# Letting the matmuls of a float32r transformer walk their 512 tokens in runs, alternating between the two halves

## The chip, the cores and the metric

One NeuronCore of a Trainium2 chip runs the whole program. The metric is the device time of one execution in microseconds; lower is better. The engines are TensorE (PE in the profile; its weight loads are PEld), VectorE (DVE), ScalarE (ACT), GpSimd (POOL) and the DMA queues that SyncE (SP) issues.

## What is computed

Two stacked blocks over one sequence of 512 tokens of width 1024, in float32. The first block has two layers: stick-breaking attention with 16 heads and a gated feed-forward of width 2816, then a layer of dilated attention and another feed-forward. The second block has a short and a long depthwise convolution with gates, a mixing product and a third feed-forward. Nearly all arithmetic is in products of the form

```
h = h + o @ w_o_a[layer]
h = h + _swiglu(_rmsnorm(h, norm_ffn[layer]), w_gate[layer], w_up[layer], w_down[layer])
```

where the left factor has 512 rows (tokens) and the weights are 1024 or 2816 wide.

## The kernel before

Activations lie transposed: the 128 partitions hold channels, the free dimension holds the 512 tokens, and eight such tiles (index k) make 1024 channels. Every float32 operand is split into a high and a low part of type float32r (`xh`, `xl` for one activation, `yh`, `yl` and `x2h`, `x2l` for others; `wh`, `wl` for the weights, `fwh`, `fwl` for a spare pair of weight buffers), and a product is the sum of three: high by high, high weight by low activation, low weight by high activation. The function `product` (line 1509) does that for one 128-wide block of outputs: for each k it waits until the weights and the activation tile are there and issues three matmuls (lines 1524 to 1526) of 128 by 128 weights with 512 tokens. All 24 of them (18 where only six k are left) add up in one PSUM bank of 512 float32: `G[0]` or `G[1]` in turn by the index s, or another bank that is passed as `bank`.

Weights come in a stream of 512 KB tiles (DMA on SP); ScalarE makes the high part (line 375), VectorE or GpSimd the low part (lines 806 and 1448). A "unit" u is one pair of such tiles, s = 0 and s = 1. Other engines empty the banks while TensorE fills the other one; they are ordered by counting semaphores alone, and TensorE issues its work in the order written in its own program. That order is the list at lines 1752 to 1788, and it falls into four stretches that matter here:

- `attention(0)`, `output(0)`, `ffn(0)`: 0 to about 616 us.
- `attention(1)`, `output(1)`, `ffn(1)` and a `joint` unit: about 616 to 1230 us.
- from `wide_square(Z[4], ...)` and `first_unit(U_CONF, ...)` at line 1760 to the `joint` unit at line 1783 (convolutions, gates and the mixing product): about 1230 to 1675 us.
- from `first_unit(U_FFN[2], ...)` at line 1784 to the end (third feed-forward): about 1675 to 2051 us.

The units `joint` (line 1552) and `first_unit` (line 1560) work on 256 tokens at a time (`HALVES`), so that the norm of the first 256 tokens can start early; their matmuls have 256 columns. By the loop bounds the numbers of product matmuls in the four stretches are 2352, 2316, 1824 and 1500 of 512 columns and 0, 72, 192 and 168 of 256 columns: 7992 and 432 in all.

TensorE also does work that is not in `product`: scores (line 1629), transposes (1648, 1675), the weighting of values (1666), masks (1610) and sums over the partitions by a matrix of ones (1539, 1541, 1693, 1712, 1735, 1771, 1776), which have plain float32 operands. All operands of TensorE that the trace shows, in `product` and elsewhere, take their columns one after another.

Of the kernel before, what the change touches and what calls it, by code (L numbers as in the profile page):

```python
# [47 lines left out]
U_WO = (12, 62)  # L48
U_FFN = (16, 66, 140)
U_CONF, U_SHORT, U_GA, U_GB, U_CO, U_OUT = 100, 108, 120, 128, 132, 136  # L50

ADA_TILES = PARTS[0] + KD + PARTS[1]
ROWS = 4
# [58 lines left out]
def wait(eng, sem, value):  # L112

    if isinstance(value, int) and value <= 0:
        return
    eng.wait_ge(sem, value)
# [18 lines left out]
def build_program(nc, x_t, const_d, vec_d, stream, ada_w, c_row, out_t):  # L135
    with ExitStack() as ctx:
# [1369 lines left out]

        @block.tensor
        def _(eng):
            def product(u, s, src_h, src_l, ready, before, kt=KD, ks=None, bank=None, half=None, at=None, first=False,
                        done=used):  # L1510

                cols = slice(0, SEQ) if half is None else HALVES[half]
                total = (G[s] if bank is None else bank)[:, cols if at is None else HALVES[at]]
                hi, lo = (fwh[s], fwl[s]) if first else (wh[s], wl[s])
                for k in (range(kt) if ks is None else ks):
                    if k == 0:
                        eng.wait_ge(w_lo, 2 * u + s + 1)
                        if bank is None:
                            wait(eng, evac[s], u)
                    if ready is mod_lo:  # L1520
                        eng.wait_ge(ready[k % 2], before // 2 + k // 2 + 1)
                    else:
                        eng.wait_ge(ready, before + k + 1)
                    eng.matmul(total, hi[:, k, :], src_h[:, k, cols], start=k == 0, stop=False)  # L1524
                    eng.matmul(total, hi[:, k, :], src_l[:, k, cols], start=False, stop=False)  # L1525
                    mm = eng.matmul(total, lo[:, k, :], src_h[:, k, cols], start=False, stop=k == kt - 1)  # L1526
                    if k == kt - 1 and done is not None:
                        mm.then_inc(done, 1)

            def steps(u0, pairs, src_h, src_l, ready, before, kt=KD):  # L1530
                with eng.Fori(u0, u0 + pairs) as u:
                    for s in range(2):
                        product(u, s, src_h, src_l, ready, before, kt)

            def wide_half(out, half, added, count, total, last, ready, value):

                cols = HALVES[half]
                eng.wait_ge(added, count)
                eng.matmul(out[:, cols], ones, total[:, cols], start=True, stop=False)
                eng.wait_ge(ready, value)  # L1540
                eng.matmul(out[:, cols], ones, last[:, cols], start=False, stop=True).then_inc(wide, 1)

            def wide_square(out, half, joint, rnd):

                ready = (sq_ready, KD * (rnd + 1)) if half else (half_sq, 3 * joint + 2)
                wide_half(out, half, half_added, 2 * joint + half + 1, ssum, sq[1], *ready)

            def wide_second(out, half):

                wide_half(out, half, sq2_added, KD + half + 1, ssum2, tmp[1], sq2_ready, KD + 2 * half)  # L1550

            def joint(u, src_h, src_l, ready, before, kt, first_sum):

                for s in range(2):
                    product(u, s, src_h, src_l, ready, before, kt, half=0, done=half_used)
                product(u, 0, src_h, src_l, ready, before, kt, bank=LATE[0], half=1, at=0)
                first_sum()
                product(u, 1, src_h, src_l, ready, before, kt, bank=LATE[1], half=1, at=0)

            def first_unit(u, src_h, src_l, before, sums):  # L1560

                for half in range(2):
                    for k in range(KD):
                        for s in range(2):
                            product(u, s, src_h, src_l, mod_lo, before + KD * half, ks=[k], half=half, first=True,
                                    done=used if half else None)
                        if half == 0 and k in sums:
                            sums[k]()

            def second_unit(u, src_h, src_l, before):  # L1570

                product(u, 0, src_h, src_l, mod_lo, before, bank=O)
                product(u, 1, src_h, src_l, mod_lo, before)
# [151 lines left out]
            def ffn(which, src_h, src_l, hid_h, hid_l, x_before, count=None, ready=x_lo):  # L1725
                u, f = U_FFN[which], FT * which
                for part, nt in enumerate(PARTS):

                    if part == 0 and which == 2:
                        second_unit(u + 1, src_h, src_l, x_before)  # L1730
                        steps(u + 2, nt - 2, src_h, src_l, ready, x_before)
                    elif part == 0:
                        product(u, 0, src_h, src_l, ready, x_before)
                        eng.wait_ge(sq_added, count)
                        eng.matmul(O[:, :], ones, ssum[:, :], start=True, stop=True).then_inc(wide, 1)
                        product(u, 1, src_h, src_l, ready, x_before)
                        steps(u + 1, nt - 1, src_h, src_l, ready, x_before)
                    else:
                        steps(u, nt, src_h, src_l, ready, x_before)
                    u += nt  # L1740
                    steps(u, KD // 2 - (which > 0 and part == 2), hid_h, hid_l, a_lo, f, nt)
                    u, f = u + KD // 2, f + nt

            def output(layer):

                for s in range(2):
                    product(U_WO[layer], s, yh, yl, o_lo, PAIRS * layer, ks=[KD - 1])
                for s, ks in enumerate((range(7, KD), range(KD))):
                    product(U_WO[layer] + 1, s, yh, yl, o_lo, PAIRS * layer, ks=ks, bank=Z[s], first=True)
                steps(U_WO[layer] + 2, 2, yh, yl, o_lo, PAIRS * layer)  # L1750

            attention(0)
            output(0)
            ffn(0, xh, xl, yh, yl, KD, KD * (Q_FFN0 + 1))
            attention(1)
            output(1)
            ffn(1, xh, xl, yh, yl, 3 * KD, KD * (Q_FFN1 + 1))
            joint(U_CONF - 1, yh, yl, a_lo, 2 * FT - PARTS[2], PARTS[2], lambda: wide_second(O, 0))
            eng.wait_ge(half_evac, 2 * J_MIX + 1)
            wide_square(Z[4], 0, J_MIX, Q_FIN)  # L1760
            first_unit(U_CONF, xh, xl, 0, {3: lambda: wide_second(O, 1), 5: lambda: wide_square(Z[4], 1, J_MIX, Q_FIN)})
# [19 lines left out]
            steps(U_CO, 4, yh, yl, u_lo, 0)  # L1781
            steps(U_OUT, 3, xh, xl, mix_lo, 0)
            joint(U_FFN[2] - 1, xh, xl, mix_lo, 0, KD, lambda: wide_square(O, 0, J_FFN, Q_FFN2))
            first_unit(U_FFN[2], yh, yl, 2 * KD, {3: lambda: wide_square(O, 1, J_FFN, Q_FFN2)})
            ffn(2, yh, yl, xh, xl, 3 * KD, ready=mod_lo)
            joint(U_END - 1, xh, xl, a_lo, 3 * FT - PARTS[2], PARTS[2], lambda: wide_square(O, 0, J_OUT, Q_OUT))
# [69 lines left out]
```

## Time and profile before

| what | value |
|---|---|
| median of the two runs | 2050.78 us (2050.72 to 2050.85) |
| span of the profiled execution, its own time | 2050.8 us |
| TensorE matmul, busy | 2016.6 us (98%) |
| VectorE, ScalarE, GpSimd, busy | 1066.4, 798.3, 629.0 us |
| granted TensorE clock, mean | 0.997 |

The profiled execution is one execution, and its span (first to last instruction) lies between the two timed runs, so nothing has to be added around it. A matmul's listed duration reaches from its start to the modelled end of its flow through the array, and matmuls overlap; so the rate of TensorE is read from the distance between the starts of neighbours and not from the durations.

### The profile page before, as it was taken

The numbers are of one execution on the slowest core, as the hardware profiler recorded it, in microseconds if no ns is written. First come the engines' busy times: TensorE is split into PE (matmuls) and PEld (weight loads), VectorE is DVE, ScalarE is ACT, GpSimd is POOL, SyncE is SP. The second block draws the span as 40 slices with busy tenths as digits, with TensorE's granted clock in tenths as the row PEclk, the third lists the DMA queues.
The fourth block names the chain that finished last, engine by engine and source line by source line (L and its number), as shares of the span: only waits on it lengthen the run. The fifth ranks groups of instructions, "written<-read, shape, count | busy, mean of one in ns | idle before, by whom it ended". The sixth has DMA issues, their size and how long they took to land.

```text
span 2050.8 us, 28727 instructions
## 1 busy us (share of the span) xinstructions
PE 2016.6 (98%) x9556; PEld 1645.1 (80%) x9556; DVE 1066.4 (52%) x1445; ACT 798.3 (39%) x1182; POOL 629.0 (31%) x416
## 2 busy tenths in 40 slices
PE   7999999999999999999999999999999999999997
PEld 5777788888887777788888888888888888888886
DVE  6666644343465666544343456699855552332324
ACT  5545443342253444454332354222227352222224
POOL 1111255341134333246341254444444031001013
PEclk9999999999999999999999999999999999999999
DMA  4122244443234344244443332233323323333333
GB/s 155 62 72 82 83 143 166 162 144 102 92 112 93 82 84 111 77 140 174 151 146 99 95 123 73 94 101 92 102 92 93 102 83 99 95 95 100 92 102 103
DMA packets 64036, 218.80 MB, mean 107 GB/s; under 512 B 7792, under 2 KB 9968, under 8 KB 63856
## 3 DMA queue, kind: packets, MB, share of 16 engines
q1 hardware_dynamic: 60912, 213.96, 32.8%
q0 software_dynamic: 3072, 4.20, 1.6%
q8 instruction: 27, 0.44, 0.1%
q14 instruction: 25, 0.20, 0.0%
HBM read 211.83 MB, written 2.10 MB: 104 GB/s over the span
## 4 chain that ended last, share of the span: by engine, by line
PE 92%; DVE 3%; issue 2%; ACT 1%; POOL 1%; DMA 1%; DVEq 0%; SPq 0%; ACTq 0%; POOLq 0%
PE G L1524 28%; PE G L1526 28%; PE G L1525 28%; PE Z L1648 2%; PE O L1666 2%; PE Z L1629 2%; PE Z L1524 1%; PE Z L1526 1%; PE Z L1525 1%; DVE ez L940 0%; DVE sp L923 0%; DMA raw<-stream 0%; DVE Z L1053 0%; PE O L1675 0%; DMA qkv<-tmp 0%
## 5 line engine op out<-in xcount | busy, mean ns | idle before, releaser
L375 ACT ACTIVATE wh<-raw 128x1024 fp32r<-128x1024 f32 x338 | 358.5, 1061 | 970.0 <-PE G L1526 957.5
L1524 PE MATMUL G<-xh,wh 128*128 128x512 f32 (+1 forms) x1616 | 634.0, 392 | 10.3 <-DVE xl L835 9.5
L1525 PE MATMUL G<-xl,wh 128*128 128x512 f32 (+1 forms) x1616 | 626.9, 388 | 0.0
L1526 PE MATMUL G<-xh,wl 128*128 128x512 f32 (+1 forms) x1616 | 626.9, 388 | 0.0
L806 DVE TENSOR_TENSOR wl<-raw,wh 128x1024 fp32r<-128x1024 f32 x277 | 385.5, 1392 | 180.8 <-ACT wh L375 177.6
L1524 PEld LDWEIGHTS G<-xh,wh 128*128 128x128 f32 x1616 | 304.0, 188 | 82.8 <-issue 15.0
L1524 PE MATMUL G<-yh,wh 128*128 128x512 f32 x904 | 352.1, 389 | 3.8 <-POOL yl L1420 2.1
L1526 PEld LDWEIGHTS G<-xh,wl 128*128 128x128 f32 x1616 | 303.9, 188 | 63.3
L1525 PEld LDWEIGHTS G<-xl,wh 128*128 128x128 f32 x1616 | 304.2, 188 | 61.6 <-issue 1.0
L1526 PE MATMUL G<-yh,wl 128*128 128x512 f32 x904 | 350.6, 388 | 0.0
L1525 PE MATMUL G<-yl,wh 128*128 128x512 f32 x904 | 350.5, 388 | 0.0
L1448 POOL TENSOR_TENSOR wl<-raw,wh 128x1024 fp32r<-128x1024 f32 x63 | 152.9, 2427 | 190.8 <-ACT wh L375 190.8
L1524 PEld LDWEIGHTS G<-yh,wh 128*128 128x128 f32 x904 | 169.7, 188 | 41.2 <-POOL yl L1420 3.5
L1526 PEld LDWEIGHTS G<-yh,wl 128*128 128x128 f32 x904 | 169.7, 188 | 35.0
L1525 PEld LDWEIGHTS G<-yl,wh 128*128 128x128 f32 x904 | 169.8, 188 | 34.6 <-issue 0.2
L1418 POOL TENSOR_TENSOR af<-si,us 128x512 f32<-128x512 f32 x44 | 57.7, 1311 | 336.7 <-DVE us L1026 336.7
L1100 DVE SCALAR_TENSOR_TENSOR Z<-cin,vec,Z 128x512 f32<-128x512 f32 x224 | 151.7, 747 | 0.0
L1405 POOL TENSOR_TENSOR araw<-araw,cs 128x1024 f32<-128x1024 f32 x48 | 121.0, 2527 | 32.1 <-DMA araw<-ada_w 27.8
L1314 POOL TENSOR_TENSOR ssum<-ssum,sq 128x512 f32<-128x512 f32 x42 | 62.5, 1489 | 197.8 <-ACT sq L389 197.8
L1424 POOL TENSOR_TENSOR xl<-csb,xh 128x512 f32 x22 | 35.5, 1613 | 284.3 <-ACT xh L589 284.3
L844 DVE TENSOR_TENSOR h<-G,h 128x512 f32 (+1 forms) x58 | 40.1, 691 | 142.3 <-PE G L1526 142.3
L1026 DVE TENSOR_TENSOR us<-G,rstd 128x512 f32<-128x512 f32 x44 | 30.4, 691 | 128.2 <-PE G L1526 128.2
(245 smaller groups left out, 1970.5 us busy)
## 6 DMA issues: line engine op xcount, KB each, us to landing
raw<-stream SPq DMA_DIRECT2D x340, 512.0 KB, 3.5
araw<-ada_w SPq DMA_DIRECT2D x48, 512.0 KB, 4.3
fraw<-stream SPq DMA_DIRECT2D x8, 512.0 KB, 4.7
qkv<-tmp POOLq DMA_DIRECT2D x64, 64.0 KB, 4.0
h<-x_t SPq DMA_DIRECT2D x8, 256.0 KB, 6.8
out_t<-h SPq DMA_DIRECT2D x16, 128.0 KB, 1.8
con<-const_d SPq DMA_DIRECT2D x1, 1344.0 KB, 10.3
cs<-c_row SPq DMA_DIRECT2D x1, 512.0 KB, 4.2
```

What stands on the lines that cost most here:

```text
L375: eng.activation(wh[s][:, :, :], raw[s][:, :, :], ACT.Copy).then_inc(w_hi, 1)
L806: eng.tensor_tensor(wl[s][:, :, :], raw[s][:, :, :], f32(wh[s][:, :, :]), ALU.subtract).then_inc(w_lo, 1)
L1100: eng.scalar_tensor_tensor(tile(acc, t) if k == CONF_K - 2 else total, window, weight, total, ALU.mult, ALU.add).then_inc(tap_d, 1)
L1314: eng.tensor_tensor(ssum[:, :], ssum[:, :], sq[s][:, :], ALU.add).then_inc(sq_added, 1)
L1405: eng.tensor_tensor(araw[s][:, :], araw[s][:, :], cs[:, :], ALU.mult).then_inc(ada_times, 1)
L1418: eng.tensor_tensor(af[:, :], si[:, :], us[:, :], ALU.mult).then_inc(a_raw, 1)
L1448: eng.tensor_tensor(wl[s][:, :, :], raw[s][:, :, :], f32(wh[s][:, :, :]), ALU.subtract).then_inc(w_lo, 1)
L1524: eng.matmul(total, hi[:, k, :], src_h[:, k, cols], start=k == 0, stop=False)
L1525: eng.matmul(total, hi[:, k, :], src_l[:, k, cols], start=False, stop=False)
L1526: mm = eng.matmul(total, lo[:, k, :], src_h[:, k, cols], start=False, stop=k == kt - 1)
L1629: mm = eng.matmul(Z[c][:, o:o + w], st[x][rows, blk], mv[y][rows, cols], start=first, stop=False, skip_group_check=True)
L1648: mm = eng.transpose(Z[c][:, o + BLK * (q - b):o + BLK * (q - b) + BLK], ez[:, cq, at:at + BLK], ident)
```

## The change

The tokens of every matmul in `product` are read in another order, and its bank is written in the same order. The token range of n columns (512, or 256 in the half units) is cut into two halves, and the walk takes a run of b columns from the first half, then the run at the same place of the second half, then the next run of the first half, and so on. The access pattern has two levels more than before: runs (a), halves (two), columns in a run (b). The run length is 16 in the first stretch, 64 in the second, 4 in the third and 128 in the fourth. The columns of the token operand and of the bank are permuted alike, so each sum lands where it landed before. Nothing else is changed: the instructions, their number, their order and their waits stay.

```diff
+RUNS = (16, 64, 4, 128)
...
+            run = [RUNS[0]]
+
             def product(u, s, src_h, src_l, ready, before, kt=KD, ks=None, bank=None, half=None, at=None, first=False,
                         done=used):
...
+                def apart(tokens):
+                    return tokens.rearrange("p (two a b) -> p a two b", two=2, b=min(run[0], tokens.shape[-1] // 2))
...
-                    eng.matmul(total, hi[:, k, :], src_h[:, k, cols], start=k == 0, stop=False)
-                    eng.matmul(total, hi[:, k, :], src_l[:, k, cols], start=False, stop=False)
-                    mm = eng.matmul(total, lo[:, k, :], src_h[:, k, cols], start=False, stop=k == kt - 1)
+                    eng.matmul(apart(total), hi[:, k, :], apart(src_h[:, k, cols]), start=k == 0, stop=False)
+                    eng.matmul(apart(total), hi[:, k, :], apart(src_l[:, k, cols]), start=False, stop=False)
+                    mm = eng.matmul(apart(total), lo[:, k, :], apart(src_h[:, k, cols]), start=False, stop=k == kt - 1)
...
             ffn(0, xh, xl, yh, yl, KD, KD * (Q_FFN0 + 1))
+            run[0] = RUNS[1]
             attention(1)
...
             joint(U_CONF - 1, yh, yl, a_lo, 2 * FT - PARTS[2], PARTS[2], lambda: wide_second(O, 0))
+            run[0] = RUNS[2]
             eng.wait_ge(half_evac, 2 * J_MIX + 1)
...
             joint(U_FFN[2] - 1, xh, xl, mix_lo, 0, KD, lambda: wide_square(O, 0, J_FFN, Q_FFN2))
+            run[0] = RUNS[3]
             first_unit(U_FFN[2], yh, yl, 2 * KD, {3: lambda: wide_square(O, 1, J_FFN, Q_FFN2)})
```

## Rows read from the trace of the kernel before

**Rows 1.** The page's head and busy times

```profile
span 2050.8 us, 28727 instructions
PE 2016.6 (98%) x9556; PEld 1645.1 (80%) x9556; DVE 1066.4 (52%) x1445; ACT 798.3 (39%) x1182; POOL 629.0 (31%) x416
```

**Rows 2.** The page's chain that ended last, by engine

```profile
PE 92%; DVE 3%; issue 2%; ACT 1%; POOL 1%; DMA 1%; DVEq 0%; SPq 0%; ACTq 0%; POOLq 0%
```

**Rows 3.** TensorE's longest waits: line, releaser, us in total, times, longest

```profile
PE G L1524 <- DVE xl L835: 9.5, 3, 8.1
PE Z L1629 <- POOL kl L1371: 4.1, 2, 3.6
PE G L1524 <- POOL yl L1420: 2.1, 2, 1.1
```

**Rows 4.** Busy time in the four stretches (windows view)

```profile
core 0: us, PE busy (x) PEld busy (x) DVE busy (x) ACT busy (x) POOL busy (x), PEclk, DMA share, GB/s
0.00:614.00 614.00, 600.52 (x2920) 484.32 (x2921) 322.00 (x365) 269.58 (x389) 169.69 (x108) 1.00 0.35 115
614.00:1226.00 612.00, 603.72 (x2896) 484.64 (x2896) 309.16 (x488) 256.14 (x424) 226.35 (x175) 0.99 0.39 114
1226.00:1666.00 440.00, 438.49 (x1994) 363.66 (x1994) 299.49 (x442) 153.34 (x207) 173.07 (x86) 1.00 0.31 95
1666.00:2050.80 384.80, 373.84 (x1752) 312.44 (x1750) 135.75 (x153) 119.27 (x164) 59.85 (x49) 0.99 0.31 96
```

**Rows 5.** Groups of line 1524 by shape, the two largest

```profile
L1524 PE MATMUL G<-xh,wh 128*128 128x512 f32 x1588 | 625.9, 394 | 10.1 <-DVE xl L835 9.5 <-DVE wl L806 0.4 <-POOL xl L1424 0.2
L1524 PE MATMUL G<-yh,wh 128*128 128x512 f32 x892 | 348.6, 391 | 3.6 <-POOL yl L1420 2.1 <-issue 1.4
```

**Rows 6.** Timeline of TensorE, products of 512 columns: start, duration in us

```profile
1000.40 0.39 PE L1524 MATMUL G<-xh,wh 128*128 128x512 f32 x1
1000.62 0.39 PE L1525 MATMUL G<-xl,wh 128*128 128x512 f32 x1
1000.85 0.39 PE L1526 MATMUL G<-xh,wl 128*128 128x512 f32 x1
1001.08 0.39 PE L1524 MATMUL G<-xh,wh 128*128 128x512 f32 x1
...
1061.60 0.39 PE L1524 MATMUL G<-xh,wh 128*128 128x512 f32 x1
...
1500.32 0.39 PE L1524 MATMUL G<-xh,wh 128*128 128x512 f32 x1
...
1502.36 0.39 PE L1524 MATMUL G<-yh,wh 128*128 128x512 f32 x1
```

**Rows 7.** Timeline of TensorE, products of 256 columns

```profile
1224.26 0.28 PE L1524 MATMUL Z<-yh,wh 128*128 128x256 f32 x1
...
1226.06 0.28 PE L1524 MATMUL Z<-yh,wh 128*128 128x256 f32 x1
...
1242.05 0.28 PE L1524 MATMUL G<-xh,fwh 128*128 128x256 f32 x1
...
1242.39 0.28 PE L1524 MATMUL G<-xh,fwh 128*128 128x256 f32 x1
```

**Rows 8.** Windows view, then timeline, of a stretch at the lower clock

```profile
639.40:646.20 6.80, 5.62 (x31) 4.69 (x32) 2.63 (x12) 0.64 (x2) 1.13 (x1) 0.50 0.27 77
...
645.75 0.61 PE L1525 MATMUL G<-xl,wh 128*128 128x512 f32 x1
646.17 0.41 PE L1526 MATMUL G<-xh,wl 128*128 128x512 f32 x1
```

**Rows 9.** Timeline of TensorE, float32 sums of 256 columns, two instructions each

```profile
1235.25 0.59 PE L1539 MATMUL O<-con 128*128 128x256 f32 x2
1235.68 0.59 PE L1541 MATMUL O<-tmp,con 128*128 128x256 f32 x2
```

## Prediction

> **What bounds the kernel now.** The page's busy times come first: TensorE is busy for 2016.6 of 2050.8 us, and the next engine, VectorE, for 1066.4 [rows 1]. Busy TensorE alone proves little, because matmuls overlap, so the chain comes next: 92% of it is TensorE's own work and 2% issue, and no other engine has more than 3% [rows 2]. TensorE's list of waits agrees: the longest entry is 9.5 us in all, the next 4.1 and 2.1 [rows 3]. The table by stretches shows that this holds everywhere: even in the third, where VectorE is busiest, it works 299.5 of 440 us [rows 4]. So the time is the number of matmul columns by the rate at which TensorE takes them, and that rate is the thing to read.
>
> It is read from start to start. In the second stretch 270 products of 512 columns lie between the starts at 1000.40 and 1061.60 us, 90 groups of three at 0.68 us each [rows 6]: 61.20/270 = 226.7 ns a matmul, or 0.443 ns a column. In the third stretch nine take 2.04 us, which is 226.7 ns again [rows 6]. The clock there is granted in full [rows 4], 2.4 GHz, and 512 columns at one a step would be 213.3 ns. So 13.3 ns of each matmul are not the array's steps. Two rows narrow down what they are. With 256 columns the quickest stretch has 0.34 us for three, 113.3 ns each [rows 7]: half of 226.7, so the loss goes with the columns (one step in seventeen) and is no fixed price of an instruction. And at the lower of the two levels, 1.2 GHz (granted 0.50), two starts are 0.42 us apart [rows 8], where 512 steps are 0.427 us: no loss is left. So at full clock something besides the array, which hands it the columns or takes its sums, runs at 2.26 columns per ns and has no slack at all. That is what this change touches, since it changes only the order in which columns are fetched and sums are written.
>
> **The change, part by part.** Removed: nothing. Added: no instruction, wait, DMA or byte. The 7992 products of 512 columns and 432 of 256 (the loop bounds; 3 x (1588 + 892) = 7440 of the former stand in the two largest groups [rows 5]) keep their length, their weight loads and their order. Products are 7992 x 0.2267 = 1811.5 us and 432 x about 0.118 = 51 us, 1863 of 2050.8 us; scores, transposes and sums, some 188 us with the gaps, are not touched. What is new is a jump between the halves after each run: 32 runs of 16 per 512 columns in the first stretch, 8 of 64 in the second, 128 of 4 in the third and 4 of 128 in the fourth; in the half units 4 of 64, 64 of 4, and in the fourth stretch two runs of 128, which is the old order.
>
> The longer pattern of an instruction could cost its issue something. Each product now waits 227 ns behind its predecessor, and half-size ones are issued every 113 to 120 ns [rows 7], so up to about 100 ns more per issue would be hidden in the 512-column ones. I take nothing.
>
> No row shows a TensorE operand that jumps, so the price of a jump is bounded from both sides.
>
> *Below:* a gain is possible, since 13.3 ns per matmul are lost somewhere in fetching or storing, and another order might spare them. Then a product would take 213.3 ns: 7992 x 13.3 = 106.6 us, and in the 256-column ones 432 x 6.7 ns = 2.9 us.
>
> *Above:* the slowest rate of columns in the trace at full clock is that of the float32 sums, two instructions of 256 columns in 0.43 us [rows 9], 215 ns each, half the rate of the products. If jumps forced that rate everywhere, 512 columns would take 430 ns: 7992 x 203 = 1622 us, and 432 x 97 ns = 42 us, together 1664 us more.
>
> Between them, the price nearest to a row: if a jump loses one array step, as each 16 columns do now, it is 0.417 ns.
>
> I take nothing per jump. Every run is at least four columns, 16 bytes in both operands, and starts at a multiple of that; each column is still fetched and stored once; the number of bytes per matmul is what it was; and the loss already there goes with the columns by two row pairs. A stream whose limit is a number of columns per ns, whatever they are, does not see their order. The weakness of this is that the rows show the limit for consecutive columns alone.
>
> The Trainium skill speaks against the change in one place and for it in another. PSUM — Partial Sum Buffer (Specifications) gives cachelines of 8 bytes and says that any non-contiguous access pattern slows matmuls significantly; by that the sum would be nearer to the upper end, in all stretches, and it is a rival below. Advanced Engine Details and Errata (PSUM Cachelines) has the same sentence, and adds that every two consecutive elements should be contiguous for best throughput; by that, runs of 4 or more cost nothing. No row here shows a jump, so the trace cannot choose.
>
> **Sum.** 2050.8 (span of the profiled execution; the runs' median is 2050.78, so nothing is added) + 0 = 2050.8 us. If the price is zero, what can still move are the few waits [rows 3], a few us at most: 2046 to 2056 us. A measurement of this kernel can tell about 2% from no change.
>
> **The rivals.**
>
> *A, slower: each jump costs one array step.* The existing loss of one step in each 16 columns may be the price of moving to a new piece of memory; then each run that ends early pays it too. Price: 0.417 ns by the jumps. First stretch 2352 x 32 x 0.417 = 31.4 us, second 2316 x 8 x 0.417 = 7.7, third 1824 x 128 x 0.417 = 97.4 and 192 x 64 x 0.417 = 5.1, fourth 1500 x 4 x 0.417 = 2.5: 144 us, 2195 us. It decides from the first matmul on, because TensorE has no slack [rows 2]. For it: the limit is outside the array [rows 8], so near the memories. Against it: a loss per column count explains the same rows without any boundary.
>
> *B, faster: the alternation spares the loss.* If consecutive columns collide in one part of a memory and the halves lie in different parts, the 13.3 ns go. 2050.8 - 109.5 = 1941 us. For it: the loss is real and outside the array [rows 6, 8], and the other engines have room in all stretches [rows 4]. Against it: for four different run lengths it would have to work each time.
>
> *C, slower in the third stretch alone: runs of 4 fall to half rate.* Both halves are 1024 bytes apart, and after each four columns the walk goes to the other one; if both lie in the same part of a memory, every run waits for the one before. At the rate of the sums: 1824 x 203 = 370 us, 192 x 97 ns = 19 us, 2440 us. For it: no slack. Against it: nothing in the trace shows a memory that resents an address distance.
>
> *D, slower everywhere: any jump halves the rate.* 2050.8 + 1664 = 3715 us. This is the rule of the PSUM page taken at its widest. Against it: with 128 columns in a run, three jumps in a matmul would have to cost 203 ns.
>
> *E: the pattern does nothing*, for instance because the instruction is built with the plain order. Then the time stays too: 2051 us.
>
> **How the numbers follow.** Forecast 0.59, E 0.02, A 0.19, B 0.08, C 0.10, D 0.02. The predicted time is the forecast's, 2050.8 us. Same within 2% is 0.59 + 0.02 = 0.61, faster is B, 0.08, and slower is A, C and D, 0.31. The range leaves out B, C and D, 0.20 in all, and reaches from 2040 us to 2205 us, A's 2195 with a little room.
>
> **What would show it.** Right: starts of products 226.7 ns apart in every stretch, TensorE's busy time 2016 us, the four stretches 614, 612, 440 and 385 us long as now. A would show spacings of 240, 230, 280 and 228 ns, B 213 ns, C about 430 ns in the third stretch alone and 226.7 elsewhere, D 430 ns everywhere. The forecast is wrong if any stretch has a spacing that is more than 2 ns from 226.7; which stretch it is tells whether the number of jumps, their distance or the shortness of the runs has a price.

## The result, and the profile after

The changed kernel takes 2120.61 us (2120.02 to 2121.2) against 2050.78 us: a ratio of 1.0339, 95% interval 1.032 to 1.0358. It is slower by 3.4%, outside the 2% of "same" and inside the range. The profiled execution has a span of 2119.4 us, 68.6 us more than the one of before.

The page of the changed kernel, head, busy times and chain, answers to [rows 1, 2]:

```profile
span 2119.4 us, 28727 instructions
PE 2087.7 (99%) x9556; PEld 1654.6 (78%) x9556; DVE 1068.0 (50%) x1445; ACT 802.4 (38%) x1182; POOL 625.1 (29%) x416
...
PE 93%; DVE 3%; issue 1%; POOL 1%; ACT 1%; DMA 1%; DVEq 0%; SPq 0%; POOLq 0%; ACTq 0%
```

The number of instructions is the same, VectorE, ScalarE and GpSimd work as long as before to within 4.1 us, and TensorE's busy time has grown by 71.1 us (that of its weight loads, which overlap it, by 9.5). The three longest entries of TensorE's list of waits (line, releaser, us in total, times, longest), against [rows 3], are the waits of before:

```profile
PE G L1531 <- DVE xl L837: 8.9, 1, 8.9
PE Z L1636 <- POOL kl L1373: 3.5, 2, 3.3
PE G L1531 <- POOL yl L1422: 1.9, 2, 1.1
```

So the products themselves are slower. The timeline of TensorE in the changed kernel, one place in each stretch (start, duration in us), answers to [rows 6]:

```profile
400.01 0.40 PE L1532 MATMUL G<-yl,wh 128*128 128x512 f32 x1
...
402.41 0.40 PE L1533 MATMUL G<-xh,wl 128*128 128x512 f32 x1
...
1000.34 0.39 PE L1531 MATMUL G<-yh,wh 128*128 128x512 f32 x1
...
1001.70 0.39 PE L1531 MATMUL G<-yh,wh 128*128 128x512 f32 x1
...
1499.97 0.41 PE L1531 MATMUL G<-xh,wh 128*128 128x512 f32 x1
...
1502.97 0.41 PE L1531 MATMUL G<-xh,wh 128*128 128x512 f32 x1
...
1899.99 0.39 PE L1532 MATMUL G<-yl,wh 128*128 128x512 f32 x1
...
1902.03 0.39 PE L1532 MATMUL G<-yl,wh 128*128 128x512 f32 x1
```

Between the two rows of each pair lie 10, 6, 12 and 9 matmuls. That is 240.0 ns each with runs of 16, 226.7 with runs of 64, 250.0 with runs of 4 and 226.7 with runs of 128. The first and the third stretch are slower, the second and the fourth are not.

The first product of each stretch gives the lengths. In the kernel before:

```profile
616.77 0.39 PE L1524 MATMUL G<-xh,wh 128*128 128x512 f32 x1
...
1230.97 0.44 PE L1524 MATMUL G<-xh,fwh 128*128 128x256 f32 x1
...
1674.77 0.31 PE L1524 MATMUL G<-yh,fwh 128*128 128x256 f32 x1
```

In the changed kernel:

```profile
644.97 0.40 PE L1531 MATMUL G<-xh,wh 128*128 128x512 f32 x1
...
1257.44 0.45 PE L1531 MATMUL G<-xh,fwh 128*128 128x256 f32 x1
...
1743.50 0.28 PE L1531 MATMUL G<-yh,fwh 128*128 128x256 f32 x1
```

The stretches grew by 28.2, -1.7, 42.3 and -0.1 us, 68.7 in all (the span's 68.6, rounded). From the spacings one expects 2352 x 13.3 = 31.3 us in the first and 1824 x 23.3 = 42.5 in the third. The third fits. The first falls short by 3 us, because its products did not all start out at 226.7 ns. In the whole timeline of that stretch, the neighbouring 512-column products that start less than 300 ns apart (some 2250 of the 2352) have a mean distance of 227.5 ns before, with single ones up to 240, and of 240.0 after; 2250 times 12.5 ns are the 28 us that were measured. The second stretch is shorter for the most part because of the clock, and not because of its runs. In both executions TensorE waits some 3.5 us for `kl` early in this stretch, and the granted clock then falls to 0.50, the level of 1.2 GHz: from 639.40 to 646.20 us before [rows 8], and for half as long after, as the windows view of the changed kernel has it:

```profile
669.26:672.66 3.40, 3.40 (x24) 2.66 (x20) 1.83 (x8) 0.00 (x0) 0.00 (x0) 0.50 0.16 65
```

From the first score after that wait to the fourth product behind it, TensorE took 5.85 us before and 4.85 after. That is 1.0 of the 1.7 us; the rest was not followed up. How long the lower clock lasts there changes from one execution to another: in the kernels below it is 6.8 us with the runs in the reads alone, 3.4 with the runs in the bank alone and 6.8 with long runs.

### The profile page after: what moved, and what is told of

Its sections match the earlier page's. It is cut to its first block, busy times and chain, and to the rows that moved or that the text cites. A ratio compares the mean times of both kernels' runs of the same rounds, so it can differ in the third digit from the quotient of the medians.

```text
span 2119.4 us, 28727 instructions
## 1 busy us (share of the span) xinstructions
PE 2087.7 (99%) x9556; PEld 1654.6 (78%) x9556; DVE 1068.0 (50%) x1445; ACT 802.4 (38%) x1182; POOL 625.1 (29%) x416
## 4 chain that ended last, share of the span: by engine, by line
PE 93%; DVE 3%; issue 1%; POOL 1%; ACT 1%; DMA 1%; DVEq 0%; SPq 0%; POOLq 0%; ACTq 0%
PE G L1531 29%; PE G L1533 28%; PE G L1532 28%; PE Z L1655 2%; PE O L1673 2%; PE Z L1636 2%; PE Z L1531 1%; PE Z L1533 1%; PE Z L1532 1%; DVE ez L942 0%; DVE sp L925 0%; DMA raw<-stream 0%; DMA qkv<-tmp 0%; PE O L1682 0%; DVE wl L808 0%
## 5 line engine op out<-in xcount | busy, mean ns | idle before, releaser
L1531 PE MATMUL G<-xh,wh 128*128 128x512 f32 (+1 forms) x1616 | 652.7, 404 | 9.7 <-DVE xl L837 8.9
L1532 PE MATMUL G<-xl,wh 128*128 128x512 f32 (+1 forms) x1616 | 646.7, 400 | 0.0
L1533 PE MATMUL G<-xh,wl 128*128 128x512 f32 (+1 forms) x1616 | 646.6, 400 | 0.0
L1531 PE MATMUL G<-yh,wh 128*128 128x512 f32 x904 | 358.4, 396 | 3.4 <-POOL yl L1422 1.9
L1533 PE MATMUL G<-yh,wl 128*128 128x512 f32 x904 | 356.9, 395 | 0.0
L1532 PE MATMUL G<-yl,wh 128*128 128x512 f32 x904 | 356.9, 395 | 0.0
```

Of the source, the lines that this page charges most:

```text
L1531: eng.matmul(apart(total), hi[:, k, :], apart(src_h[:, k, cols]), start=k == 0, stop=False)
L1532: eng.matmul(apart(total), hi[:, k, :], apart(src_l[:, k, cols]), start=False, stop=False)
L1533: mm = eng.matmul(apart(total), lo[:, k, :], apart(src_h[:, k, cols]), start=False, stop=k == kt - 1)
```

## The experiments

**Which side pays: the reads or the bank?** Two kernels have the runs on one side alone, so their sums stand in permuted token order; the instructions and the waits are those of the change. The diff shows the first of the three matmuls.

```diff
+# reads_only: the bank in plain order
-eng.matmul(apart(total), hi[:, k, :], apart(src_h[:, k, cols]), ...)
+eng.matmul(total, hi[:, k, :], apart(src_h[:, k, cols]), ...)
+# writes_only: the tokens in plain order
+eng.matmul(apart(total), hi[:, k, :], src_h[:, k, cols], ...)
```

> The tokens are read in the runs of the change, but the bank is written in plain order, so the sums stand in permuted token order. Theory Fetch (the price is paid where the tokens are read): starts of products 240, 226.7, 250 and 226.7 ns apart in the four stretches, as with the whole change, and about 2120 us. Theory Store (the price is paid where the bank is written): 226.7 ns in all four, about 2051 us. Theory Both (each side pays its part): in between, for instance 233 and 238 ns, about 2085 us.

Measured: 2121.53 us, ratio 1.0344 (1.0326 to 1.0361). In its timeline, rows of the first and third stretch:

```profile
399.90 0.40 PE L1531 MATMUL G<-yh,wh 128*128 128x512 f32 x1
...
401.34 0.40 PE L1531 MATMUL G<-xh,wh 128*128 128x512 f32 x1
...
1499.87 0.42 PE L1531 MATMUL G<-xh,wh 128*128 128x512 f32 x1
...
1501.37 0.42 PE L1531 MATMUL G<-xh,wh 128*128 128x512 f32 x1
```

Six matmuls lie in each pair: 240 and 250 ns, the whole price of the change.

> The tokens are read in plain order and the bank is written in the runs of the change, so the sums stand in permuted token order. Theory Fetch: 226.7 ns in all four stretches, about 2051 us. Theory Store: 240, 226.7, 250 and 226.7 ns, about 2120 us. Theory Both: in between, and the surpluses of this run and of the one that only reads in runs add up to those of the whole change (13.3 and 23.3 ns).

Measured: 2051.02 us, ratio 1.0001 (0.9991 to 1.001). Its timeline has, at the same two places:

```profile
400.31 0.39 PE L1531 MATMUL G<-xh,wh 128*128 128x512 f32 x1
...
400.99 0.39 PE L1531 MATMUL G<-xh,wh 128*128 128x512 f32 x1
...
1499.88 0.39 PE L1531 MATMUL G<-yh,wh 128*128 128x512 f32 x1
...
1501.92 0.39 PE L1531 MATMUL G<-yh,wh 128*128 128x512 f32 x1
```

Three matmuls in 0.68 us and nine in 2.04 us, 226.7 ns both times. Theory Fetch holds, Store and Both fall: the bank may be written in these runs for nothing, and the reads pay everything. This is against the rule that the prediction had weighed, in the Trainium skill, PSUM — Partial Sum Buffer (Specifications), that any non-contiguous access pattern slows matmuls significantly; in the bank it did not, for runs of 4 to 128 columns. Runs of a single column were not measured.

**Does the price belong to the run length or to the stretch?**

```diff
-RUNS = (16, 64, 4, 128)
+RUNS = (32, 8, 2, 16)
```

> The change with runs of 32, 8, 2 and 16 columns in the four stretches. Theory Jump (rival A of the prediction: one array step of 0.417 ns for each jump): 233, 253, 333 and 240 ns, and some 290 us over the kernel before. Theory Block (one step of the 1.2 GHz clock is lost per 32 columns or per run, whichever is shorter, with a ceiling for short runs that the 250 ns of runs of 4 shows): 226.7 ns for 32, between 240 and 250 ns for 8, at least 250 ns for 2, and 240 ns for 16 in the fourth stretch too, which had none with runs of 128; 2145 us or more. If the price belonged to a stretch and not to the run length, the first and third stretch would stay at 240 and 250 ns and the fourth at 226.7.

Measured: 2314.32 us (a single run). Its timeline, one pair of rows in each stretch:

```profile
400.18 0.40 PE L1531 MATMUL G<-xh,wh 128*128 128x512 f32 x1
...
401.60 0.40 PE L1531 MATMUL G<-xh,wh 128*128 128x512 f32 x1
...
999.71 0.41 PE L1531 MATMUL G<-yh,wh 128*128 128x512 f32 x1
...
1001.90 0.40 PE L1531 MATMUL G<-yh,wh 128*128 128x512 f32 x1
...
1339.68 0.51 PE L1531 MATMUL G<-xh,wh 128*128 128x512 f32 x1
...
1341.65 0.51 PE L1531 MATMUL G<-xh,wh 128*128 128x512 f32 x1
...
2000.11 0.40 PE L1531 MATMUL G<-yh,wh 128*128 128x512 f32 x1
...
2001.55 0.40 PE L1531 MATMUL G<-yh,wh 128*128 128x512 f32 x1
```

By 6, 9, 6 and 6 matmuls: 237 ns for runs of 32, 243 for 8, 328 for 2 and 240 for 16. The price goes with the run length (16 has 240 in the fourth stretch too). Jump missed 32 and 8 and came near for 2 (333); Block missed 32, where it had none. Neither counts right. Divided by the jumps in a product, the surplus over 226.7 is 0.62 ns for runs of 32, 0.42 for 16, 0.25 for 8, 0.18 for 4 and 0.40 for 2, so there is no fixed price of a jump.

**The same by itself.** After the last product of the kernel before, blocks of 24 matmuls were appended, when hardly anything else runs.

```diff
             wide_square(O, 1, J_OUT, Q_OUT)
+            def runs(b, ways=2):
+                return lambda tokens: tokens.rearrange("p (w a b) -> p a w b", w=ways, b=b)
+            def bench(i, read, write, n=24, ...):
+                src = (xh, yh)[i % 2]
+                for j in range(n):
+                    s, k = j % 2, j // 2 % KD
+                    eng.matmul(write(Z[i % 2][:, :]), wh[s][:, k, :], read(src[:, k, :]), ...)
```

> The kernel before with 23 blocks of matmuls appended at the end of TensorE's program, on operands that are no longer needed; the sums are not used, and the other engines are nearly idle then. Blocks of 24 products of 512 columns: plain; runs of 32, 16, 8, 4, 2 on both sides; runs of 16, 8, 4, 2 in the reads alone; the same in the writes alone; runs of 16 and of 4 over eight parts instead of two halves (jumps of 64 columns instead of 256); runs of 16 and plain order with no adding up in the bank; bf16 operands in plain order, runs of 16 and of 4; float32 operands in plain order and in runs of 4. All theories: plain 226.7 ns. Fetch: the blocks with runs in the reads alone equal those with both (240 for 16, 250 for 4), and those in the writes alone are at 226.7. Store: the other way round. If the limit is bytes fetched per ns, bf16 has no loss in plain order (213 to 216 ns) and little in runs; if it is columns stored per ns, bf16 has 226.7 as well. Float32 operands, at half the rate, 430 ns with and without runs. If the distance of the jump is what costs, runs over eight parts differ from runs over two halves.

Measured: in the timeline a block is one row, and the distance of its start from the next block's, divided by 24, is the spacing. Some of these rows, in order of time: both sides in runs of 16, of 8 and of 4; then the bank alone in runs of 8, 4 and 2, and the row after them; then bf16 in plain order (one record missing: 23), in runs of 16 and of 4, and float32 in plain order and in runs of 4.

```profile
2048.93 5.92 PE L1800 MATMUL Z<-xh,wh 128*128 128x512 f32 x24
2054.70 6.00 PE L1800 MATMUL Z<-yh,wh 128*128 128x512 f32 x24
2060.53 6.19 PE L1800 MATMUL Z<-xh,wh 128*128 128x512 f32 x24
2066.55 8.32 PE L1800 MATMUL Z<-yh,wh 128*128 128x512 f32 x24
...
2105.95 5.60 PE L1800 MATMUL Z<-yh,wh 128*128 128x512 f32 x24
2111.39 5.60 PE L1800 MATMUL Z<-xh,wh 128*128 128x512 f32 x24
2116.83 5.60 PE L1800 MATMUL Z<-yh,wh 128*128 128x512 f32 x24
2122.27 5.90 PE L1800 MATMUL Z<-xh,wh 128*128 128x512 f32 x24
...
2146.16 5.13 PE L1811 MATMUL Z<-xh,idb 128*128 128x512 bf16 x23
2151.12 5.34 PE L1811 MATMUL Z<-yh,idb 128*128 128x512 bf16 x24
2156.30 5.60 PE L1811 MATMUL Z<-xh,idb 128*128 128x512 bf16 x24
2161.74 10.46 PE L1806 MATMUL Z<-yh,con 128*128 128x512 f32 x24
2172.04 10.46 PE L1806 MATMUL Z<-xh,con 128*128 128x512 f32 x24
```

5.77, 5.83 and 6.02 us: 240, 243 and 251 ns with both sides in runs of 16, 8 and 4 (340 for 2, 237 for 32). The first few matmuls of a block are slower; behind them, runs of 4 alternate between 246 and 254 ns, 250 on the mean as in the third stretch. Runs of 2 had 328 ns in the kernel with other runs and have 340 here, which was not followed up. The blocks with runs in the reads alone have the same values, 240, 243, 251 and 340. Those with runs in the bank alone have 5.44 us, 226.7 ns, down to runs of 2 (the first of them, behind the slow block of runs of 2, 5.48 us). So neither neighbouring engines nor attention are needed for it. Runs of 16 without adding up in the bank also have 240. Bf16 in plain order has 215.7 ns (4.96/23): at half the bytes per column the 13 ns of plain order are almost gone, though as many columns are stored, so they come with what is fetched and not with the columns that are stored. The weights of these blocks are bf16 too (97 ns a load instead of 190), but the next set of blocks shows that shorter weight loads alone do not take the loss away. Whether it is the bytes or the type as such was not tried apart; a limit of bytes per ns would fit the two kinds of 4-byte operands, float32r with the loss at one column a step and float32 nearly without it at half the rate. Bf16 in runs of 16 has 216 and in runs of 4 has 227. Float32, at half the rate, has 429 ns an instruction in plain order (12 products of two instructions each); for its runs of 4 the row has the same duration, 10.46 us. A last finding was not expected: over eight parts instead of two halves, runs of 4 cost 278 ns instead of 251.

**Is the longer pattern free when the runs are long?**

```diff
-RUNS = (16, 64, 4, 128)
+RUNS = (64, 64, 64, 128)
```

> The change with runs of 64 columns in the first three stretches and 128 in the fourth. Theory Length (short runs in the reads are the whole cost; the longer access pattern as such costs nothing): 226.7 ns in all four stretches and the time of before, 2051 us within 0.3%. Theory Pattern (a part of the cost comes with the two more levels of the pattern or with the changed code): something between 2051 and 2120 us. Rival A of the prediction (0.417 ns for each jump): 230 ns in the first three stretches, 2351 + 2316 + 1824 products by 3.3 ns, 22 us more than before.

Measured: 2051.24 us, ratio 0.9999 (0.9989 to 1.0009). Theory Length holds: the longer pattern and the changed code cost nothing, and the short runs in the first and third stretch are the whole 3.4%. The 22 us of rival A did not come.

**What in a read has the price?** A second set of blocks, all written in plain order, varied how far the parts lie from each other (by other numbers of parts, and by two parts cut from two neighbouring tiles), the number of weight columns, the start of the read and the type.

```diff
+            def apart_by(c, b):
+                return lambda row: row[:, 0:2 * c].rearrange("p (w c) -> p w c", w=2)[:, :, 0:SEQ // 2].rearrange(
+                    "p w (a b) -> p a w b", b=b)
+            for i, (read, m) in enumerate(((plain, P), (runs(64), P), ..., (plain, 64), (plain, 32), ...)):
+                bench(i, read, m)
```

> The kernel before with 24 blocks of 24 matmuls of 512 columns appended at the end, all written to the bank in plain order, to see what in the reads has the price. Theory Jump count: only the number of jumps matters, so runs of 4 cost 250 ns at every distance between the two parts and runs of 16 cost 240. Theory Distance: the cost of runs of 4 depends on how far apart the parts lie (before it was 250 ns for 1024 bytes and 278 for 256), so parts 512, 128, 64 bytes, 2048 bytes and 1040, 1056, 1088 and 1152 bytes apart differ among each other by more than 5 ns. Theory Weight load: the 13 ns over 512 steps that plain order has come from the loads of the weights that run beside it; then weights of 64 and 32 columns bring plain order to 220 and 216 ns, and runs of 16 and 4 shrink too; otherwise all of them stay at 226.7, 240 and 250. Theory Line: what counts is how often a 16-byte line is visited; then bf16 in runs of 8 columns (64 visits) stays at 216, in runs of 4 (128 visits) at 227, in runs of 2 (256 visits) it is at about 340, as float32r in runs of 2 was; and a plain read that starts 8 bytes into a line has 129 visits and stays at 226.7.

Measured, as ns per matmul:

| read | distance between parts | ns |
|---|---|---|
| runs of 64, of 128 | 1024 bytes | 226.7, 226.7 |
| runs of 4 | 64, 128, 512 bytes | 226, 247, 268 |
| runs of 4 | 1040, 1056, 1088, 1152, 2048 bytes | 249, 243, 242, 240, 250 |
| runs of 16 | 128, 512, 1088, 1152 bytes | 240, 232, 240, 240 |
| plain, started 8 bytes later | - | 234 |
| plain, weights of 64, 32 columns | - | 230, 232 |
| runs of 16, of 4, weights of 32 columns | 1024 bytes | 240, 247 |
| bf16 in runs of 8, 4, 2 | 512 bytes | 216, 227, 271 |
| bf16 in runs of 4 | 128 bytes | 218 |

The rows with runs of 4 and parts 512, 128 and 64 bytes apart, and the row after them:

```profile
2078.35 6.59 PE L1808 MATMUL Z<-yh,wh 128*128 128x512 f32 x24
2084.78 6.08 PE L1808 MATMUL Z<-xh,wh 128*128 128x512 f32 x24
2090.70 5.59 PE L1808 MATMUL Z<-yh,wh 128*128 128x512 f32 x24
2096.13 5.72 PE L1808 MATMUL Z<-xh,wh 128*128 128x512 f32 x24
```

6.43, 5.92 and 5.43 us for 24 matmuls with 128 jumps each. Theory Distance holds and Jump count falls: the same number of jumps costs from nothing to 41 ns, and in bf16 runs of 4 take 218 ns at 128 bytes against 227 at 512. But one thing goes along with the short distances: they were made by cutting the row into 4, 16 or 32 parts, so the order of the visits changes with them. From 1024 bytes on there are two parts throughout, and there the distance alone moves runs of 4 between 251 and 240 ns. Theory Weight load falls as it was put: fewer weight columns, with loads of 134 and 110 ns instead of 190, did not shorten plain order. Theory Line fits bf16 in runs of 8 and 4 and misses the rest (271 instead of 340, 234 instead of 226.7). The Trainium skill, SBUF — State Buffer (Specifications), gives SBUF lines of 16 bytes, asks for at least two hits per line for full bandwidth and says that each cross to a new line pays a penalty. Runs of 2 have two hits per visit and are far from full bandwidth, 340 ns. Runs of 4 visit as many 16-byte pieces as plain order, 128, and yet take from 226 to 278 ns by where the next piece lies. So that rule is not enough for this case.

**Does distance decide in the whole kernel?** Runs of 4 everywhere, each next run 16 columns further on.

```diff
-return tokens.rearrange("p (two a b) -> p a two b", two=2, b=min(run[0], tokens.shape[-1] // 2))
+return tokens.rearrange("p (w a b) -> p a w b", a=4, b=4)
```

> Runs of 4 columns in all four stretches, on both sides, but the next run is 16 columns (64 bytes) further on instead of in the other half, four passes over the row: 128 jumps in each product of 512 columns, as in the third stretch of the change. Theory Length (what costs is that a run is short, 23.3 ns per product in runs of 4): 250 ns in all stretches, 7992 x 23.3 ns = 186 us more than before, some 2237 us. Theory Distance (what costs is where the next run lies; the appended blocks had 227.0 ns for this walk): 227 ns and the time of before, 2051 us within 0.5%.

Measured: 2044.07 us, ratio 0.9967 (0.9956 to 0.9978). Theory Length falls by 193 us; Distance holds, and the kernel is even 0.3% quicker than the one before. Rows of its timeline in the second and the fourth stretch:

```profile
1043.89 0.38 PE L1532 MATMUL G<-xl,wh 128*128 128x512 f32 x1
...
1057.29 0.38 PE L1532 MATMUL G<-xl,wh 128*128 128x512 f32 x1
...
1799.69 0.38 PE L1531 MATMUL G<-yh,wh 128*128 128x512 f32 x1
...
1803.09 0.38 PE L1531 MATMUL G<-yh,wh 128*128 128x512 f32 x1
```

Sixty matmuls in 13.40 us are 223.3 ns, below the 226.7 of plain order; at the second place fifteen in 3.40 us are 226.7. So some places gain and others do not. Counted as for the first stretch above, the mean distance in the four stretches went from 227.5, 227.7, 226.8 and 226.7 ns to 226.5, 225.2, 226.2 and 226.7; most of the gain is in the second.

**Is 226.7 ns a ceiling?**

```diff
+            def walk(tokens, a, b):
+                return tokens if a == 1 else tokens.rearrange("p (w a b) -> p a w b", a=a, b=b)
...
```

> The kernel before with 20 blocks of 48 products of 512 columns appended at the end, each block in the order of the kernel (two weight tiles, eight k, three products each), half of them on one activation and half on the other. The walks take pieces of b columns at a steps of b: (pieces of 4, next piece 32, 64 or 128 bytes further), (8; 64, 128), (16; 128, 256), (32; 256), (64; 512), and plain order. The walk with pieces of 4 and 64 bytes was 0.3% quicker than plain order in the whole kernel, though the appended blocks of the earlier run had 227.0 ns for it. Theory Collision (the 13 ns that plain order loses are collisions with the weight loads beside it, which depend on addresses): some walk stays below 224 ns on the mean of a block, and the two activations differ. Theory Ceiling (226.7 ns is a ceiling of the fetch that no order can pass): every block is at 226.6 or above, and the gain in the whole kernel came from the 256-column units and the places beside other engines' work.

The first row of the second block with pieces of 4 and 64 bytes, and that of the block after it, 48 products later:

```profile
2093.43 0.38 PE L1797 MATMUL Z<-yh,wh 128*128 128x512 f32 x1
...
2104.31 0.40 PE L1797 MATMUL Z<-xh,wh 128*128 128x512 f32 x1
```

Measured by the mean of a block without its first three distances: plain order and pieces of 64 columns 227; pieces of 4 with the next one 32, 64 and 128 bytes on 231, 227 and 247; of 8 with 64 and 128 bytes 232 and 231; of 16 with 128 and 256 bytes 240 both; of 32 with 256 bytes 237. No block's mean is below 226.6, and the two activations agree within 0.6 ns, as Ceiling had it. But the run before it had 223.3 ns for sixty products of 512 columns in a row, so 226.7 is no ceiling of the fetch either. Both theories fail in a part. The single distances tell a little more. In these blocks the walk with pieces of 4 and 64 bytes repeats seven of them, 225, 226, 220, 222, 221, 234 and 239 ns, whose mean is 226.7. The kernel with this walk throughout repeats the same seven in its fourth stretch, where it gains nothing, and another four, 230, 224, 221 and 218 ns, whose mean is 223.3, at the place of the second stretch shown above. The bank is written in plain order in the blocks and in pieces in that kernel's fourth stretch, so the order in the bank does not make the difference. What decides between the two patterns stays open.

## Why the prediction was right or wrong

- **What bounds the kernel: right.** TensorE had no slack: the 13.3 and 23.3 ns more per product went into the span, all but the 3 us of the first stretch, whose products were slower than 226.7 ns on the mean already, and the longest waits stayed as they were.
- **The rate and its loss: right as rows, half right as a reading.** The 13.3 ns of plain order do lie outside the array. The text left open whether they belong to the fetch or to the bank; bf16 at 215.7 ns, with as many columns stored, puts them on the fetch, and the free runs in the bank show that its order has no price. The reading of a limit of 2.26 columns per ns, whatever they are, does not hold: bf16 passes it, runs of 16 and 4 stay below it, and a walk of 64 bytes had 223.3 ns in places.
- **"I take nothing per jump": the step that failed.** It was right for runs of 64 and 128 (226.7 ns) and wrong for 16 (240.0) and 4 (250.0). The reason given, that a limit by the number of columns does not see their order, was carried over from rows that all had columns one after another; the text named this weakness and still gave the case 0.59. What the runs showed in its place: the reads pay, by the length of a run and by where the next one lies, and the bank pays nothing. The forecast of 2050.8 us was 69.8 us too low. The range, up to 2205 us, held the time only because it had been stretched for rival A; the forecast's own range, 2046 to 2056 us, did not.
- **Rival A had the direction right and the size wrong.** Its spacings were 240, 230, 280 and 228 ns; measured were 240.0, 226.7, 250.0 and 226.7. Its 144 us came out as 69.8. That runs of 16 met its 0.417 ns exactly is a coincidence: the price per jump goes from 0 to 0.62 ns with the run length, and changes with the place of the next run as well.
- **Rival C** asked whether addresses at a distance collide. Where the next run lies does have a part in the price, but runs of 4 went to 250 ns and not to 430. **D** (any jump halves the rate) and **B** (a gain of 13.3 ns everywhere) did not come, though a walk in 64-byte steps was 0.3% quicker than plain order. **E** falls by the 240 ns.
- **Issue cost of the longer pattern: nothing, right**, shown by the kernel with long runs.
- **What would show it:** the test by spacing, stretch by stretch, told the cases apart at once, and the busy time alone would not have.

Why 64 bytes are free, 256 bytes dearest and runs of 64 free at 1024 bytes is not settled by these runs. That the price is paid in the reads is shown; what in a read has it is not.

## What to carry to other kernels

When a stream of float32r matmuls runs at full clock, read its start-to-start distance against one column per step. If something is over, as the 13.3 ns here, the operand fetch and not the array may set the pace, and then the order in which the moving operand is walked can have a price; a kernel with the runs in the reads alone, and one with the runs in the bank alone, tell which side it is. Here it was best to walk the moving operand in order or in runs of 256 bytes and more, and the bank could be written in runs for nothing. Before paying for short runs, try where the next run lies: 128 jumps per matmul cost between nothing and 51 ns by that.

## What was not expected of the hardware

- Writing the bank in runs of 2 columns that alternate between halves cost nothing: 226.7 ns.
- Runs of 4 float32r columns cost nothing with the next run 64 bytes on, 20 ns at 128 bytes, 51 at 256, 41 at 512 and 24 at 1024 (the number of parts the row was cut into changed with the distance).
- Pushing the two 1024-byte halves apart by another 16 to 128 bytes lowered runs of 4 step by step, 251, 249, 243, 242 and 240 ns.
- Fewer weight columns made plain matmuls slower, 230 and 232 ns for 64 and 32 columns against 226.7 for 128.
- A walk in 64-byte steps ran sixty products in a row at 223.3 ns, quicker than reading straight on.
